# Four moves in the order of a hybrid block's kernel: memory values between the memory mixing, one decay product per score block, gates between memory keys, LRU weights first

## The chip, the cores and the metric

One Trainium2 chip, eight cores, one launch. Every core computes 64 of the 512 output rows and reads all weights itself; there is no exchange between cores. The time is that of the slowest core in device microseconds. One core has five engines with a queue each (TensorE, here PE; VectorE, DVE; ScalarE, ACT; GpSimd, POOL; SyncE, SP), which meet only at semaphores, and sixteen DMA engines that bring the weights from HBM into SBUF.

## The reference

```
def mixer_sublayer(h, mem, g_pre, w_in, ...):
    u = rms_norm(h, g_pre)
    z = u @ w_in
    y_a = rg_lru(causal_depthwise_conv(z[..., :D], conv_w, conv_b), w_r, b_r, w_i, b_i, lam)
    q, k, v = ...                                   # 8 heads of 128 out of z
    log_f = jax.nn.log_sigmoid(z[..., OFF_F:OFF_F + FOX_HEADS] + b_f)
    y_b = forgetting_attention(q, k, v, log_f)      # logits + c_q - c_k, c = cumsum(log_f), causal
    kv = rms_norm(mem, g_mem) @ w_mem_kv
    y_c = memory_attention(mq, mem_k, mem_v)        # 4 heads of 256 over 256 memory rows
    gates = jax.nn.sigmoid(z[..., OFF_GATE:...] + b_gate)
    merged = gates[0] * (y_a @ w_pa) + gates[1] * (y_b @ w_pb) + gates[2] * (y_c @ w_pc)
    return h + rms_norm(merged @ w_o, g_post)

def mlp_sublayer(h, g_pre, w_up, w_down, g_post):
    act = jnp.square(jax.nn.relu(rms_norm(h, g_pre) @ w_up))
    return h + rms_norm(act @ w_down, g_post)
```

x is 512 x 1024, mem 256 x 1024, the MLP 4096 wide, all in float32.

## The kernel before

Each core works on a window of 512 rows that ends with its own 64. The recurrence and the forgetting attention see the whole window, everything else the own rows. Weights come as slots of 1 MB (`raw0` to `raw17`, `stream`), four to a matrix of 1024 x 1024: q, mq (queries of the memory attention), gc, ga, gb (gates), wmk and wmv (keys and values of the memory), pa, pc, pb (branches), wk, wv, wo, up0 to up3, dn0 to dn3. The eight lru blocks have slots of 512 KB (`lru_raw`). K and V of both attentions are never formed: wk is applied to the queries (`fox_q`), the scores are products of `fox_q` with the transposed window `uT`, the probabilities mix the window's rows, and wv is applied to the result; with wmk, `memT`, mem_mix and wmv it is the same for the memory.

Two lists set the order. `SLOTS` numbers the slots; from it `assign` gives each its buffer and `LOAD_ORDER` the order of loads on SP's queue, and each load waits until its buffer is free. Ten buffers (`LATE_BUFFERS`) lie in room that other tensors hold at first; 8 and 9 are memory tensors until the last mem_mix (`mm_done` 4). `STEPS` is the order of all work; each engine walks it and emits what it has to do in each step. So a step's place in the list moves it on every engine at once, and nothing is reordered later.

A product of a weight slot with own rows (`half_gemm`, L922) has four matmuls of 512 columns in float32, which the trace counts as eight passes. Window products are split in a high and a low part in fp32r (`product`: L912, L913, L914), one pass each. wmk and wk (`by_halves`, L929) have 32 matmuls of 64 columns per slot, 64 passes. TensorE's other steps of interest: lru (L912 to L914), forget, turn (L951), mem_scores, mem_turn (L1085), mem_mix, decay (L1150, the running sum of the forget terms c: decay times the triangle `tri`, into bank 3), wmv (L990), nat_turn yc (L963, transposes of y_c), scores. DVE makes the low parts (L675), and in step decay it turns bank 3 into c_hi and c_lo; `c_ready` says so, and both wk0 and the first score block wait for it. In step nat yc DVE copies wmv's result to `nat`, behind its low parts of wk0.

A score block ends with these products, two for c over 8 rows of heads and one for the mask:

```
for part in (c_hi, c_lo):
    mm(dst, head_of_r[0:HEADS, i * P:(i + 1) * P], part[0:HEADS], start=False, stop=False)
mm(dst[:, T - OWN:T], pair[0:OWN], causal[0:OWN], start=False, stop=True).then_inc(fs_done, 1)
```

## Time and profile before

| | us |
|---|---|
| median of 2 runs (348.07 and 351.45) | 349.76 |
| profiled execution | 349.61 |
| its span, core 6, first to last instruction | 348.1 |
| spans of all cores | 337.3 to 348.1 |
| PE busy | 317.4 (91%) |
| DVE busy | 115.7 (33%) |
| ACT busy | 104.8 (30%) |
| DMA | 99.53 MB, mean 286 GB/s |

A pass of a matmul is put in the trace with a modelled end, so neighbours overlap: from start to start 0.23 us, where a row says 0.39. "Granted clock" is the share of TensorE's full clock in a stretch. Idle time that ends with a release carries the name of what released it; "issue" is idle time for which the profile shows nothing.

### The profile page before, as it was taken

The numbers are of one execution on the slowest core, as the hardware profiler recorded it, in microseconds if no ns is written. First come the engines' busy times: TensorE is split into PE (matmuls) and PEld (weight loads), VectorE is DVE, ScalarE is ACT, GpSimd is POOL, SyncE is SP. The second block draws the span as 40 slices with busy tenths as digits, with TensorE's granted clock in tenths as the row PEclk, the third lists the DMA queues.
The fourth block names the chain that finished last, engine by engine and source line by source line (L and its number), as shares of the span: only waits on it lengthen the run. The fifth ranks groups of instructions, "written<-read, shape, count | busy, mean of one in ns | idle before, by whom it ended". The sixth has DMA issues, their size and how long they took to land.

```text
span 348.1 us, 5225 instructions; the slowest of 8 cores (337.3 to 348.1 us)
## 1 busy us (share of the span) xinstructions
PE 317.4 (91%) x1960; PEld 181.4 (52%) x1960; DVE 115.7 (33%) x198; ACT 104.8 (30%) x167; POOL 27.6 (8%) x45
## 2 busy tenths in 40 slices
PE   2759999999999959999699999999978999999993
PEld 0535665556655556475577764888435433333330
DVE  0853645862845661413303328211012100000001
ACT  4731449857383740420302224101022000000001
POOL 2003002002020070004000021000000000000000
PEclk9999999999999997999989999999999988888886
DMA  7999999999954999799999609964999999999960
GB/s 187 316 346 333 300 292 361 340 328 347 331 187 133 307 306 339 205 289 322 287 368 340 253 2 293 302 250 121 304 329 340 325 355 333 344 346 347 344 256 30
DMA packets 15404, 99.53 MB, mean 286 GB/s; under 512 B 1866, under 2 KB 1994, under 8 KB 4500
## 3 DMA queue, kind: packets, MB, share of 16 engines
q1 hardware_dynamic: 13680, 94.12, 81.6%
q0 software_dynamic: 832, 2.38, 2.5%
q10 hardware_dynamic: 868, 2.71, 2.2%
q8 instruction: 16, 0.26, 0.3%
q14 instruction: 8, 0.07, 0.1%
HBM read 98.94 MB, written 0.26 MB: 285 GB/s over the span
## 4 chain that ended last, share of the span: by engine, by line
PE 81%; DVE 5%; DMA 5%; issue 4%; ACT 2%; SPq 1%; DVEq 0%; ACTq 0%
PE ps L922 35%; PE ps L912 11%; PE ps L913 10%; PE ps L914 10%; DMA lru_raw<-lru_w 5%; PE ps L929 3%; PE ps L1140 3%; PE ps L1112 2%; PE ps L990 2%; PE ps L963 2%; PE ps L1049 1%; PE ps L1180 1%; PE ps L1150 1%; DVE fox_pT L675 1%; ACT ps L514 1%
## 5 line engine op out<-in xcount | busy, mean ns | idle before, releaser
L922 PE MATMUL ps<-raw,own 128*64 128x512 f32 x160 | 39.1, 624 | 0.9 <-DMA raw<-stream 0.9
L922 PE MATMUL ps<-raw,hidden 128*64 128x512 f32 x128 | 34.4, 700 | 0.0
L922 PE MATMUL ps<-raw,u2T 128*64 128x512 f32 x128 | 33.4, 683 | 0.0
L912 PE MATMUL ps<-uT,lru_hi 128*128 128x512 f32 x64 | 25.8, 403 | 3.0 <-DVE uT L675 3.0
L761 DVE SCALAR_TENSOR_TENSOR xc<-ps,params,xc 128x511 f32<-128x511 f32 (+2 forms) x24 | 18.0, 748 | 27.8 <-ACT xc L577 26.0
L913 PE MATMUL ps<-uT,lru_hi 128*128 128x512 f32 x64 | 25.0, 390 | 0.0
L914 PE MATMUL ps<-uT,lru_lo 128*128 128x512 f32 x64 | 25.0, 390 | 0.0
L922 PEld LDWEIGHTS ps<-raw,own 128*64 128x64 f32 x160 | 10.7, 141 | 23.5 <-issue 23.4
L922 PEld LDWEIGHTS ps<-raw,hidden 128*64 128x64 f32 x128 | 10.4, 157 | 22.0 <-issue 22.0
L922 PEld LDWEIGHTS ps<-raw,u2T 128*64 128x64 f32 x128 | 10.0, 153 | 20.6 <-issue 20.5
L912 PEld LDWEIGHTS ps<-uT,lru_hi 128*128 128x128 f32 x64 | 12.0, 187 | 11.0 <-issue 8.7
L749 DVE TENSOR_SCALAR nat<-ps 128x512 f32<-128x512 f32 x4 | 2.8, 692 | 43.2 <-PE ps L922 43.2
L445 POOL TENSOR_TENSOR lru_x<-lru_x,lru_t 128x512 f32<-128x512 f32 x8 | 10.1, 1286 | 79.4 <-ACT lru_t L627 79.4
L666 ACT ACTIVATE hidden<-ps 128x512 f32<-128x512 f32 x4 | 2.4, 597 | 45.1 <-PE ps L963 45.1
L1140 PE MATMUL ps<-xc,wri_raw 128*128 128x512 f32 x32 | 15.0, 592 | 0.0
L912 PE MATMUL ps<-uT,fox_q 128*128 128x512 f32 x32 | 13.5, 422 | 0.9 <-ACT yc L541 0.9
L577 ACT ACTIVATE xc<-ps,params 128x512 f32<-128x512 f32 x8 | 6.2, 778 | 24.6 <-PE ps L914 24.5
L914 PEld LDWEIGHTS ps<-uT,lru_lo 128*128 128x128 f32 x64 | 12.0, 188 | 2.6
L709 DVE RECIPROCAL stat<-stat 128x1 f32<-128x1 f32 x3 | 0.5, 163 | 38.4 <-ACT stat L516 38.4
L913 PEld LDWEIGHTS ps<-uT,lru_hi 128*128 128x128 f32 x64 | 12.0, 188 | 2.3
L912 PE MATMUL ps<-fox_pT,u_hl 128*128 128x512 f32 x32 | 12.5, 392 | 0.7 <-DVE fox_pT L675 0.7
L914 PE MATMUL ps<-uT,fox_q 128*128 128x512 f32 x32 | 13.0, 406 | 0.0
(207 smaller groups left out, 508.0 us busy)
## 6 DMA issues: line engine op xcount, KB each, us to landing
raw<-stream SPq DMA_DIRECT2D x84, 1024.0 KB, 19.2
lru_raw<-lru_w ACTq DMA_DIRECT2D x5, 512.0 KB, 10.5
u<-x_win SPq DMA_DIRECT2D x4, 512.0 KB, 7.4
lru_raw<-lru_w SPq DMA_DIRECT2D x3, 512.0 KB, 18.6
wri_raw<-w_ri SPq DMA_DIRECT2D x1, 1024.0 KB, 20.6
mem_in<-mem SPq DMA_DIRECT2D x2, 512.0 KB, 38.8
gate<-b_gate POOLq DMA_DIRECT2D x6, 128.0 KB, 15.8
g_mem_all<-g_mem POOLq DMA_DIRECT2D x1, 512.0 KB, 12.4
```

What stands on the lines that cost most here:

```text
L445: G.tensor_tensor(lru_x[s][:], lru_x[s][:], lru_t[s][:], ALU.mult).then_inc(scan_in, 1)
L577: A(xc[i % 2][:], ps[:, 4 + i % 2], ACT.Identity, scale=cols[:, CW + CONV_W - 1, i:i + 1], bias=cols[:, CB, i:i + 1]).then_inc(xc_begun, 1)
L761: ins = V.scalar_tensor_tensor(out=xc[b % 2][:, s:T], in0=ps[:, 4 + b % 2, 0:T - s], scalar=cols[:, CW + CONV_W - 1 - s, b:b + 1], in1=xc[ ...
L912: mm(dst, lhs(0), rhs(0), start=start, stop=False)
L913: mm(dst, lhs(0), rhs(1), start=False, stop=False)
L914: return mm(dst, lhs(1), rhs(0), start=False, stop=stop)
L922: ins = mm(ps[h * OWN:(h + 1) * OWN, bank], rows_k[:, kk], raw[BUFFER[n]][:, c:c + HALF], start=first and kk == 0, stop=last and kk == 1)
L929: ins = mm(ps[m * OWN:(m + 1) * OWN, bank, k * OWN:(k + 1) * OWN], w[:, m * OWN:(m + 1) * OWN], rows_k, start=start, stop=stop)
L963: ins = nc.tensor.transpose(ps[:, bank, n * P:(n + 1) * P], src[:, j * P:(j + 1) * P], ident[:])
L990: ins = mm(ps[s * OWN:(s + 1) * OWN, WMV_BANK + h, 0:NM], mem_mixed[:, k, 2 * s + h], raw[BUFFER[number]][:, c:c + NM], start=k == 0, stop ...
L1112: ins = mm(ps[s * OWN:(s + 1) * OWN, S_BANK[i], 0:P], fox_mixed[:, k, e * OWN:(e + 1) * OWN], raw[BUFFER[number]][:, c:c + P], start=k == ...
L1140: ins = mm(ps[:, 6 + g], wri_raw[:, i, g], xc[i % 2][:], start=True, stop=True)
```

## The change

- Loads: lru_raw0 comes ahead of q0. In `STEPS`, q0 stands behind turn 3 and split 0, q1 beside lru 0, and q2 and q3 both beside lru 1; later blocks are as before.
- gb and wmk slots alternate throughout: gb0, wmk0, gb1, wmk1, gb2, wmk2, gb3, wmk3. pa0 stands ahead of mem_scores.
- wmv slots stand between the mem_mix steps, decay between wmv2 and wmv3. Buffers 8 and 9 are first given to later slots (pc2, pc3 for wk3, pc0), and GpSimd's late loads wait for pa3 instead of gb3.
- decay is a product of high and low parts in fp32r with `tri_r`, a cast of tri in a DVE step of its own, tri, ahead of mem_turn.
- c's high and low parts and the mask are rows of one operand `c_rows` with 128 rows (0 to 7, 32 to 39 and 64 to 127), and `head_of_r` has the matching rows: one product ends a score block. DVE zeroes c_rows, casts head_of over 128 rows and copies causal ahead of the rest.
- nat yc and nat_turn yc stand between wk0 and wk1; scores 0 no longer waits for yc's copy, scores 3 does.

```
-BESIDE = four("q")[2:] + four("mq") + four("gc") + four("ga")
-BESIDE_LRU = [BESIDE[b:b + 1] if b < 2 else BESIDE[2 * b - 2:2 * b] for b in range(KD)]
+BESIDE = four("q")[1:] + four("mq") + four("gc") + four("ga")
+BESIDE_LRU = [BESIDE[max(2 * b - 1, 0):2 * b + 1] for b in range(KD)]
...
-SLOTS += [("gb", 0), ("wmk", 0), ("gb", 1)] + four("wmk")[1:] + [("gb", 2)] + four("pa") + [("gb", 3)]
+SLOTS += [("gb", 0), ("wmk", 0), ("gb", 1), ("wmk", 1), ("gb", 2), ("wmk", 2), ("gb", 3), ("wmk", 3)] + four("pa")
...
-LATE_BUFFERS = {8: NUMBER["pa", 3] + 0.5, 9: NUMBER["pa", 3] + 0.5, 10: ...
+LATE_BUFFERS = {8: NUMBER["wmv", 1] + 0.5, 9: NUMBER["wmv", 1] + 0.5, 10: ...
...
-        key=lambda n: (SINCE[n], n))
+        key=lambda n: (SINCE[n], SLOTS[n] != ("lru", 0), n))
...
-STEPS += [("turn", 2), ("high_low", 1), ("q", 0), ("turn", 3), ("high_low", 2), ("split", 0), ("high_low", 3), ("params", 0)]
-STEPS += [("q", 1), ("split", 1)]
+STEPS += [("turn", 2), ("high_low", 1), ("turn", 3), ("split", 0), ("q", 0), ("high_low", 2), ("high_low", 3), ("params", 0), ("split", 1)]
...
@@ vector, step decay
                     dve.wait_ge(c_done, 1)
                     dve.wait_ge(fox_consts, 2)
-                    V.tensor_copy(head_of_r[h], head_of[h])
+                    V.tensor_scalar(c_rows[:], head_of[:], 0.0, None, ALU.mult)
+                    link(V.tensor_copy(head_of_r[:], head_of[:]))
+                    V.tensor_copy(c_rows[OWN:P, T - OWN:T], causal[OWN:P])
                     link(V.tensor_tensor(valid_row[h], ps[h, 3], valid_row[h], ALU.add))
-                    link(V.tensor_copy(c_hi[h], valid_row[h]))
-                    V.tensor_tensor(c_lo[h], valid_row[h], c_hi[h].bitcast(F32), ALU.subtract).then_inc(c_ready, 1)
+                    link(V.tensor_copy(c_rows[h], valid_row[h]))
+                    V.tensor_tensor(c_rows[32:32 + HEADS], valid_row[h], c_rows[h].bitcast(F32), ALU.subtract).then_inc(c_ready, 1)
+                elif name == "tri":
+                    dve.wait_ge(fox_consts, 1)
+                    V.tensor_copy(tri_r[:], tri[:]).then_inc(tri_ready, 1)
@@ tensor, step decay
-                        ins = mm(ps[0:HEADS, 3, t * P:T], decay[:, t], tri[:, 0:T - t * P], start=t == 0, stop=t == NT - 1)
+                        for w in range(2):
+                            ins = mm(ps[0:HEADS, 3, t * P:T], decay_hl[:, w, t], tri_r[:, 0:T - t * P],
+                                     start=t == 0 and w == 0, stop=t == NT - 1 and w == 1)
@@ tensor, step scores
-                    for part in (c_hi, c_lo):
-                        mm(dst, head_of_r[0:HEADS, i * P:(i + 1) * P], part[0:HEADS], start=False, stop=False)
-                    mm(dst[:, T - OWN:T], pair[0:OWN], causal[0:OWN], start=False, stop=True).then_inc(fs_done, 1)
+                    mm(dst, head_of_r[:, i * P:(i + 1) * P], c_rows[:], start=False, stop=True).then_inc(fs_done, 1)
```

PE's queue around the memory keys, where mqT products are wmk slots, `own` products gb slots and `ya` products pa slots. Before:

```order
L922 MATMUL ps<-raw_43,own 64x512 x4
L929 MATMUL ps<-mqT,raw_44 64x64 x32
L951 MATMUL ps<-ident,mem_in 128x128 x8
L922 MATMUL ps<-raw_45,own 64x512 x4
L929 MATMUL ps<-mqT,raw_46 64x64 x32
L929 MATMUL ps<-mqT,raw_47 64x64 x32
L929 MATMUL ps<-mqT,raw_48 64x64 x32
L922 MATMUL ps<-raw_49,own 64x512 x4
```

The same place of the changed kernel, up to the first pa slot, behind which the memory scores stand:

```order
L938 MATMUL ps<-raw_43,own 64x512 x4
L945 MATMUL ps<-mqT,raw_44 64x64 x32
L967 MATMUL ps<-ident,mem_in 128x128 x8
L938 MATMUL ps<-raw_45,own 64x512 x4
L945 MATMUL ps<-mqT,raw_46 64x64 x32
L938 MATMUL ps<-raw_47,own 64x512 x4
L945 MATMUL ps<-mqT,raw_48 64x64 x32
L938 MATMUL ps<-raw_49,own 64x512 x4
L945 MATMUL ps<-mqT,raw_50 64x64 x32
L938 MATMUL ps<-raw_43,ya 64x512 x4
```

Two gb slots moved in between wmk slots, and one pa slot ahead of the scores.

PE's queue from decay to the scores, where `mem_mixed` products are wmv slots, `qT` products wk slots and the transposes of nat are yc's. Before, from the last gb slot on:

```order
L922 MATMUL ps<-raw_46,own 64x512 x4
L1150 MATMUL ps<-tri,decay 8x512
L1150 MATMUL ps<-tri,decay 8x384
L1150 MATMUL ps<-tri,decay 8x256
L1150 MATMUL ps<-tri,decay 8x128
L990 MATMUL ps<-raw_47,mem_mixed 64x256 x8
L990 MATMUL ps<-raw_48,mem_mixed 64x256 x8
L990 MATMUL ps<-raw_49,mem_mixed 64x256 x8
L990 MATMUL ps<-raw_50,mem_mixed 64x256 x8
L929 MATMUL ps<-qT,raw_43 64x64 x32
L929 MATMUL ps<-qT,raw_44 64x64 x32
L963 MATMUL ps<-ident,nat_77 128x128 x4
```

The changed kernel, from the third wmv slot on:

```order
L1006 MATMUL ps<-raw_49,mem_mixed 64x256 x8
L1167 MATMUL ps<-tri_r,decay_hl 8x512 x2
L1167 MATMUL ps<-tri_r,decay_hl 8x384 x2
L1167 MATMUL ps<-tri_r,decay_hl 8x256 x2
L1167 MATMUL ps<-tri_r,decay_hl 8x128 x2
L1006 MATMUL ps<-raw_50,mem_mixed 64x256 x8
L945 MATMUL ps<-qT,raw_43 64x64 x32
L979 MATMUL ps<-ident,nat_77 128x128 x4
L945 MATMUL ps<-qT,raw_44 64x64 x32
```

One wmv slot instead of four stands between decay and wk0, and yc's transposes stand ahead of wk1.

DVE's queue from the softmax of the memory to the low part of wk0 in the changed kernel:

```order
L684 TENSOR_TENSOR mem_hl<-mem_in,mem_hl 128x1024 x2
L900 CAST tri_r<-tri 128x512
L684 TENSOR_TENSOR mem_pT<-ps,mem_pT 128x512
L733 SCALAR_TENSOR_TENSOR merged<-gate,ps 128x512
L726 TENSOR_TENSOR gate<-gate,ps 128x512
L889 TENSOR_SCALAR valid_row<-valid_row 8x512
L892 TENSOR_SCALAR c_rows<-head_of 128x512
L893 CAST head_of_r<-head_of 128x512
L894 CAST c_rows<-causal 64x64
L895 TENSOR_TENSOR valid_row<-ps,valid_row 8x512
L896 CAST c_rows<-valid_row 8x512
L897 TENSOR_TENSOR c_rows<-valid_row,c_rows 8x512
```

The cast of tri stands ahead of mem_pT's low part, and three operations over 64 or 128 rows ahead of the sum that reads bank 3.

## Rows read from the trace of the kernel before

**Rows 1.** The page: busy time of PE, and the queue that brings instructions.
```profile
PE 317.4 (91%) x1960; PEld 181.4 (52%) x1960; DVE 115.7 (33%) x198; ACT 104.8 (30%) x167; POOL 27.6 (8%) x45
...
q8 instruction: 16, 0.26, 0.3%
```

**Rows 2.** Spans and granted clocks of two cores.
```profile
core 1: 337.3 us, clock 0.992
...
core 6: 348.1 us, clock 0.943
```

**Rows 3.** Timeline of core 6, 13 to 26 us (start, us, engine, line, op, idle before).
```profile
16.80 2.35 DVE L675 TENSOR_TENSOR uT<-ps,uT 128x1024 fp32r<-128x1024 f32 x2
...
19.23 1.94 PE L922 MATMUL ps<-raw,own 128*64 128x512 f32 x8 [0.88 <-DMA raw<-stream]
...
20.49 1.06 ACT L483 ACTIVATE lru_hi<-lru_raw 128x1024 fp32r<-128x1024 f32 x1 [3.51 <-DMA lru_raw<-lru_w]
...
24.16 0.47 PE L912 MATMUL ps<-uT,lru_hi 128*128 128x512 f32 x1 [2.99 <-DVE uT L675]
```

**Rows 4.** Timeline of PE on core 6, 104 to 176 us.
```profile
130.10 1.12 PE L929 MATMUL ps<-mqT,raw 128*64 128x64 f32 x16 [3.49 <-issue]
131.01 3.63 PE L922 MATMUL ps<-raw,own 128*64 128x512 f32 x8
...
141.03 5.37 PE L922 MATMUL ps<-raw,ya 128*64 128x512 f32 x24
...
156.59 2.32 PE L1150 MATMUL ps<-tri,decay 128*8 128x512 f32 x8
158.84 7.13 PE L990 MATMUL ps<-raw,mem_mixed 128*64 128x256 f32 x64
165.80 3.90 PE L929 MATMUL ps<-qT,raw 128*64 128x64 f32 x128
170.08 0.41 PE L963 MATMUL ps<-ident,nat 128*128 128x128 f32 x2 [0.38 <-DVE nat L799]
172.50 0.38 PE L963 MATMUL ps<-ident,nat 128*128 128x128 f32 x2 [2.02 <-issue]
173.82 0.77 PE L912 MATMUL ps<-uT,fox_q 128*128 128x512 f32 x1 [0.94 <-ACT yc L541]
...
174.81 0.63 PE L914 MATMUL ps<-uT,fox_q 128*128 128x512 f32 x1
```

**Rows 5.** Core 6 between the two breaks: matmuls and loads (x), PE's clock.
```profile
130.10:172.45 42.35, 40.01 (x366) 26.14 (x367) 13.87 (x27) 9.52 (x17) 4.01 (x7) 0.93 0.94 288
```

**Rows 6.** Timeline of PE on core 1, the first break and the gb slot behind it.
```profile
128.34 0.69 PE L929 MATMUL ps<-mqT,raw 128*64 128x64 f32 x16 [2.61 <-issue]
128.86 1.89 PE L922 MATMUL ps<-raw,own 128*64 128x512 f32 x8
```

**Rows 7.** Timeline of DVE on core 6, 104 to 216 us.
```profile
144.33 2.36 DVE L675 TENSOR_TENSOR mem_hl<-mem_in,mem_hl 128x1024 fp32r<-128x1024 f32 x2
...
159.09 0.41 DVE L881 CAST head_of_r<-head_of 8x512 fp32r<-8x512 f32 x1 [1.23 <-PE ps L1150]
...
160.73 0.68 DVE L884 TENSOR_TENSOR c_lo<-valid_row,c_hi 8x512 fp32r<-8x512 f32 x1
```

**Rows 8.** DMA, core 6, 127.4 to 127.8 us and 169.9 to 170.3 us.
```profile
q8 instruction: 1, 0.02, 15.6%
...
q8 instruction: 1, 0.02, 18.2%
```

**Rows 9.** Core 0 in the last stage: stretch, busy PE, PEld, DVE, ACT, POOL, clock, DMA.
```profile
272.00:336.00 64.00, 57.79 (x269) 19.33 (x267) 2.77 (x4) 2.47 (x5) 0.00 (x0) 1.00 0.98 349
```

**Rows 10.** Timeline of PE on core 6, end of the first score block.
```profile
180.50 0.39 PE L914 MATMUL ps<-uT,fox_q 128*128 128x512 f32 x1
180.82 0.49 PE L1180 MATMUL ps<-c_hi,head_of_r 8*128 8x512 f32 x1
...
181.84 2.08 PE L929 MATMUL ps<-qT,raw 128*64 128x64 f32 x64
```

More of the change, by code:

```diff
@@ L92 @@
 SINCE.update(LRU_SINCE)
-LOAD_ORDER = sorted((n for n in range(len(SLOTS)) if n not in LRU_SLOTS[LRU_RAWS:]), key=lambda n: (SINCE[n], n))
+LOAD_ORDER = sorted((n for n in range(len(SLOTS)) if n not in LRU_SLOTS[LRU_RAWS:]), key=lambda n: (SINCE[n], SLOTS[n] != ("lru", 0), n))
 RAW_BUFS = 1 + max(BUFFER.values())
@@ L133 @@
 STEPS += [("turn", 4), ("high_low", 4), ("lru_gates", KD - 1), ("gb", 0), ("wmk", 0), ("mem_q", 0), ("turn", 5), ("roots", 3), ("gb", 1)]
-STEPS += [("wmk", 1), ("mem_q", 1), ("high_low", 5), ("wmk", 2), ("states", 3), ("wmk", 3), ("mem_q", 2), ("mem_q", 3), ("gb", 2)]
-STEPS += [("mem_scores", 0)] + four("pa")[:3] + [("mem_hl", 0), ("mem_hl", 1), ("mem_turn", 0), ("pa", 3), ("branch", "pa")]
-STEPS += [("mem_mix", i) for i in range(4)] + [("gb", 3), ("gate", "gb"), ("decay", 0)] + four("wmv") + [("wk", 0), ("nat", "yc")]
-STEPS += [("wk", 1), ("nat_turn", "yc"), ("scores", 0), ("wk", 2), ("scores", 1), ("wk", 3), ("scores", 2), ("scores", 3)]
+STEPS += [("wmk", 1), ("mem_q", 1), ("high_low", 5), ("gb", 2), ("wmk", 2), ("states", 3), ("gb", 3), ("wmk", 3), ("mem_q", 2), ("mem_q", 3)]
+STEPS += [("pa", 0), ("mem_scores", 0)] + four("pa")[1:3] + [("mem_hl", 0), ("mem_hl", 1), ("tri", 0), ("mem_turn", 0), ("pa", 3)]
+STEPS += [("branch", "pa"), ("gate", "gb"), ("mem_mix", 0), ("mem_mix", 1), ("wmv", 0), ("mem_mix", 2), ("wmv", 1), ("mem_mix", 3), ("wmv", 2)]
+STEPS += [("decay", 0), ("wmv", 3), ("wk", 0), ("nat", "yc"), ("nat_turn", "yc"), ("wk", 1), ("scores", 0), ("wk", 2), ("scores", 1)]
+STEPS += [("wk", 3), ("scores", 2), ("scores", 3)]
 STEPS += four("pc")[:2] + [("u_hl", j) for j in range(NT)]
@@ L236, in build_program @@
         tri = at("tri", PR, [T])
+        tri_r = at("tri_r", PR, [T], F32R)
         head_of = at("head_of", XCT + 2, [T])
@@ L239, in build_program @@
         valid_row = at("valid_row", RR, [T])
-        c_hi = at("c_hi", XCT, [T], F32R)
-        c_lo = at("c_lo", RR, [T], F32R)
+        c_rows = at("c_rows", XCT, [T], F32R)
         f_row = at("f_row", XCT, [T])
@@ L277, in build_program @@
         decay = at("decay", CONST + 4.1875, [NT, HEADS])
+        decay_hl = at("decay_hl", CONST + 1.5, [2, NT, HEADS], F32R)
         slope = at("slope", CONST + 4.3125, [2, KD])
@@ L455, in _ @@
                                     channel_multiplier=-1).then_inc(fox_consts, 1)
-                    link(G.memset(head_of[0:HEADS], 1.0))
-                    link(G.affine_select(out=head_of[0:HEADS], in_=head_of[0:HEADS], compare_op=ALU.is_ge, fill=0.0,
-                                         base=0, pattern=[[1, T]], channel_multiplier=-OWN))
-                    G.affine_select(out=head_of[0:HEADS], in_=head_of[0:HEADS], compare_op=ALU.is_ge, fill=0.0,
-                                    base=OWN - 1, pattern=[[-1, T]], channel_multiplier=OWN).then_inc(fox_consts, 1)
+                    pool.wait_ge(fox_consts, 1)
+                    for j in range(4):
+                        link(G.tensor_copy(head_of[OWN:P, j * P:(j + 1) * P], pair[OWN:P]))
+                    link(G.memset(head_of[0:OWN], 1.0))
+                    for rows_at in (slice(0, 32), slice(32, OWN)):
+                        link(G.affine_select(out=head_of[rows_at], in_=head_of[rows_at], compare_op=ALU.is_ge, fill=0.0,
+                                             base=0, pattern=[[1, T]], channel_multiplier=-OWN))
+                        ins = G.affine_select(out=head_of[rows_at], in_=head_of[rows_at], compare_op=ALU.is_ge, fill=0.0,
+                                              base=OWN - 1, pattern=[[-1, T]], channel_multiplier=OWN)
+                        if rows_at.start == 0:
+                            link(ins)
+                        else:
+                            ins.then_inc(fox_consts, 1)
                 elif name == "u_hl" and i == NT - 1:
@@ L1173, in _ @@
                         pe.wait_ge(nat_ready, 3)
+                    elif i == 3:
                         pe.wait_ge(nat_used, 3)
```

20 lines of the change are left out of this document (11 added, 9 removed).

## The prediction

> **What bounds the kernel now.** The busy shares come first: TensorE works 317.4 us of 348.1 [rows 1]. The table by core and die says how far that can be trusted: core 6 took 348.1 us at a granted clock of 0.943, core 1 of the same program 337.3 us at 0.992 [rows 2]. So part of core 6's time is TensorE at its lower level. Then TensorE's own rows in order of time, to see where it stands still. It does so at the start, hardly at all from 24 to 106 us, and then in three places. At 24.16 us it has waited 2.99 us for VectorE [rows 3]. At 130.10 us it resumes after 3.49 us that nothing in the profile explains ("issue"), in the middle of a w_mk slot, with 16 of its 64 passes to go and no semaphore wait in the code there; at 172.50 us the same again, 2.02 us, between the second and third of four transposes; around it 0.38 us for nat and 0.94 us for yc [rows 4]. After 238 us the stretch is one stream of weights: core 0 has its DMA engines busy for 0.98 of 272 to 336 us while its TensorE idles 6 us [rows 9]. Those loads wait for buffers that the attention mixing frees before 238 us, so what is saved ahead of that point moves the end by as much, whether DMA or TensorE sets the last stage. The sum is made on core 6's profiled execution (349.61 us, span 348.1), 0.15 us under the median of the two runs, 349.76 us.
>
> **The two breaks.** The instruction queue brought 16 packets of 0.26 MB in all, 16 KB each [rows 1]; TensorE has 1960 matmuls and 1960 weight loads, and with 237 semaphore waits that I count in the program some 4157 instructions, or 260 a packet. From the end of the first break to the second lie 366 matmuls and 367 loads [rows 5] and 35 waits: 768, three times 256. So I read both breaks as TensorE at the end of a block of 256 whose successor had not come. The last 256 instructions before the first break are nearly all loads and passes of 64 columns, 0.030 us a pair (3.90 us for 128 [rows 4]): they began at 122.8 us and were through at 126.6. The packet then in flight starts at 127.4 to 127.8 us [rows 8], and TensorE resumes at 130.10: 7.3 us after the block began. At the second, the block began at 165.9 us, its packet starts at 169.9 to 170.3 [rows 8], work resumes at 172.50: 6.6 us. A block that lasts under some 7 us therefore leaves a wait while the stream is dense.
>
> The Trainium skill, Runtime: NRT & Kernel Launch, section Instruction fetch mechanics, also has 16 KiB blocks of 256 instructions, but gives TensorE room for 2048 instructions and calls the crossing of a boundary "mostly hidden"; by that the two breaks would be something else, and the gb slots would hide nothing. The trace shows three packets over exactly 768 instructions, which speaks for the blocks but not for eight of them held ahead.
>
> **gb between the wmk slots.** The instruction count ahead of this place is unchanged, so the block still begins three quarters through the second w_mk slot. Now it holds 0.45 us of that slot, a gb slot of 1.87, a w_mk slot of 1.9, gb again 1.87 and 0.86 us of the last: 6.95 us. Against 7.3 that leaves a wait of 0.4: **-3.1 us**. After the break the next eight matmuls took 3.4 us (131.22 to 134.63) and 5 small ones 0.09 us more each; on core 1 the same eight take 1.89 us [rows 4, 6]. That is the clock at its lower level after the standstill (clock 1.2 instead of 2.4 GHz), 1.5 + 0.5 = **-2.0 us** if it goes with the break; core 1 never paid it.
>
> **The start.** lru_raw0 now follows x_win directly, with the 2 MB of q0 and q1 behind it. At 274 GB/s, the mean of the first 24 us, those are 7 us, so it lands near 13.5 us instead of 20.4 [rows 3]. VectorE then sets the start: the low parts of three x tiles at 1.2 us each and that of lru_raw0, 1.2 us, one behind the other from 16.80 us, end at 21.5, so the first lru product starts at 21.7 instead of 24.16. But q1 (1.87 us) is taken out from ahead of it and stands behind: **-0.6 us**. On a core that starts the lru products earlier before, such as core 1, it is about zero.
>
> **pa0 ahead of the memory scores.** It fills the wait for mem_q_lo, but leaves two pa slots instead of three to cover the softmax. VectorE's mem_hl parts run 144.33 to 146.69 us; tri's cast (0.4 us, the cast of 8x512 that the trace has) stands behind them, then mem_pT's low part of 0.69. That ends at 147.9. TensorE, with two pa slots (3.6), the transposes (0.6) and pa3 (1.87) from 141.03 on, is there at 147.1 [rows 4, 7]: a new wait of **+0.9 us**. Bounds: 0 and 1.4.
>
> **w_mv alternating, and decay.** The same 64 w_mv and 48 memory matmuls. A change of the kind of matmul costs some 0.1 us (0.32 us from a uT product to c_hi, against the 0.23 between two of a kind [rows 10]), four more changes: +0.4. decay's eight fp32 passes cost 2.25 us [rows 4]; eight fp32r ones at 0.23, 0.17, 0.12 and 0.11 us, twice each, 1.3: -0.9. Together **-0.5 us**. Waits for mm_ready are covered by a w_mv slot of 7.06/4 = 1.77 us [rows 4] against one copy of ACT's.
>
> **A new wait at wk0.** wk0 waits for c_ready, as before, since VectorE reads bank 3. Before, four w_mv slots (7.06 us) covered the 2.5 us from decay's end at 158.91 to c_lo's at 161.41 [rows 4, 7]. Now one slot of 1.77 us does, and VectorE has 128-row work in between: zeroing c_rows 0.45, casting head_of_r over 128 rows 0.1 more, the causal copy 0.15, one more link 0.1. About 3.4 us less 1.77: **+1.6 us**. Behind it are queued all of TensorE's wk, scores and everything after. Bounds: +0.7 (the old chain) and +2.2.
>
> **yc's transposes after wk0.** nat is copied by VectorE behind wk0's low parts, so the transposes can begin 4.2 us after wk0's start (165.84 to 170.08) wherever they stand. wk1 now follows them instead of filling that time: wk0 1.95, wait 2.2, transposes 0.44, wk1 2.0, and ACT's copy of yc is off the path. Scores start 6.9 us after wk0 instead of 8.0 (173.82) [rows 4]. The block boundary now falls near the end of wk1, 6.3 us after wk0's start, so the break of 2.02 us shrinks to 0.3 and its place is taken by the wait for nat: **-1.0 us**; on core 1, whose second break is shorter, about zero.
>
> **One product per score block.** From the last uT product to wk2 it was 1.34 us for the product itself and four short passes [rows 10]; now one 512-column pass on all 128 rows, at the 0.23 us spacing, twice 0.23 and some 0.1: 0.55. Four blocks: **-3.2 us**, all on the path. Bounds -2 and -3.2. VectorE's two extra operations for decay_hl lie at some 35 us beside lru products.
>
> **At nothing** I cost the loads: TensorE waited once in 348 us for a streamed slot, 0.88 us for q1 [rows 3], so pc2 and pc3 in the late buffers, which now are held until the last memory product, keep a lead of tens of microseconds; if it is gone, each slot is 3 us. POOL's longer way to head_of begins at 126.8 us and is needed at 157; its late loads start with pa3 instead of gb3, away from the packet of the second break.
>
> **Sum** on core 6: -3.1 - 2.0 - 0.6 + 0.9 - 0.5 + 1.6 - 1.0 - 3.2 = -7.9. Core 1's terms give -2.2 (its break was 2.61 [rows 6]) + 0.9 - 0.5 + 1.6 - 3.2 = -3.4. The time is that of the slowest core, and its clock is not settled by the first break alone: TensorE gets new standstills, at 147 us and from wk0 to yc, which may lower the clock as the old ones did. I take a value between, nearer to core 6, since the slowest cores are those that paid for the clock, **-6.3 us**, so 343.5 us.
>
> **Rivals.** (1) The breaks are not what I say, or the packet still comes late. Then the gb slots bring nothing, 3.1 and 2.0 us stay: -7.9 + 5.1 = -2.8, or 347.0 us. For it: the margin is 0.4 us in 7.3, and a denser stream can hold a packet longer. Against: three packets to 768 instructions. (2) Slower: the wait for c_ready and the wait for nat, 3.8 us of standstill within 8, put the clock at its lower level for the scores. Each uT product then lasts 0.63 instead of 0.39 us in the rows, 0.43 instead of 0.23 from start to start; core 6 paid that for 7 [rows 4, 10]. The point from which it decides is 6.3/0.2 = 32 of the 97 products; if all 97 pay it is 19 us, and half of them give 349.76 - 6.3 + 9.7 = 353.2 us. Against: on every core the clock was back within one score block. (3) The clock holds: core 6's whole sum and the last stage without the lower clock, -9 us, 341 us or a little under.
>
> **How the numbers follow.** Forecast 343.5 us, chance 0.62, with its own range 341 to 346; rival 1 0.15 at 347.0; rival 2 0.05; rival 3 and a quieter last stage 0.18 at 340 to 341. Two in ten are left out by 339.5 to 348. Two per cent, about what a measurement of this kernel can tell from no change, is 7.0 us, or 342.8: faster than that are rival 3 and a good third of the forecast, 0.18 + 0.24 = 0.42; slower than 356.8 only the upper part of rival 2, 0.03; within, 0.55.
>
> **What would show it.** The break in the last w_mk slot under 1 us; decay's rows at 1.3 us; a wait of about 1.6 us ahead of wk0 put down to VectorE's c_rows, and one of 2.2 us ahead of yc's transposes put down to nat; 0.9 us ahead of the first memory product; the first lru product at 21.7 us; score blocks of 7.9 instead of 8.72 us. I am wrong if the break keeps 2 us or more, if the new waits exceed 6 us together, or if uT products stay at 0.43 us beyond the first score block.

## The result, and the profile after

The changed kernel takes **344.93 us** (median of 11 runs) against 349.38 us of the kernel before (10 runs): a ratio of **0.9862**, 95% interval 0.9821 to 0.9903. That is 1.4% faster: under two per cent, but the interval excludes no change. The forecast was 343.5 us. In some executions, whatever the kernel, the cores of one half of the chip (0 to 3, or 4 to 7) are granted a lower clock and take longer; the ratios leave these out, where too few others remained (e1_keys_in_a_row, e10_changed_again, e12_changed_shifted) there is no ratio, and the profiles of the kernel before (cores 4 to 7), e10_changed_again, e11_before_shifted and e12_changed_shifted fell in such executions.

The profiled execution took 347.81 us, 2.9 us above the median; its span is 346.2 us on core 0. Spans and granted clocks of its cores:

```profile
core 0: 346.2 us, clock 0.940
core 1: 341.5 us, clock 0.953
...
core 6: 340.3 us, clock 0.943
```

Before, core 1 had 337.3 us at 0.992 and core 6 348.1 us at 0.943 [rows 2]. The span of core 6 fell by 7.8 us, that of core 1 rose by 4.2: stages have to be compared one by one. The next table has the time between two landmarks in TensorE's queue: the median of the eight cores, and the range.

| stretch | before | after |
|---|---|---|
| start to the first lru product | 23.75 (23.3 to 24.2) | 22.2 (21.6 to 23.4) |
| to the first transposes of mem | 88.2 (87.5 to 89.1) | 90.25 (89.5 to 94.7) |
| to the first memory product | 34.6 (34.2 to 37.0) | 33.5 (all) |
| to wk0 | 17.0 (all) | 16.7 (all) |
| to the first score product | 7.7 (6.9 to 8.0) | 7.9 (6.9 to 8.4) |
| to the first attention mixing product | 42.9 (40.9 to 43.6) | 37.5 (37.5 to 38.0) |
| to wo | 41.0 | 41.0 |
| to the first w_up pass | 15.1 (one core 16.5) | 16.8 (16.5 to 16.8) |
| to the end | 74.9 (71.0 to 76.0) | 75.6 (74.7 to 76.1) |

The third row now contains gb3 (1.9 us), which stood behind the memory products before. The median of the cores' ends went from 346.1 to 341.6 us. On cores 0 to 3 alone, whose mean clock was 0.976 to 0.995 before, the mixing row fell from 42.1 to 37.8 us and the last row grew from 72.5 to 75.6; on cores 4 to 7 the last row was 75.7 to 76.0 before and stayed. PE's timeline on core 0 around the memory keys, the place of the first break [rows 4, 6]:

```profile
126.44 2.03 PE L945 MATMUL ps<-mqT,raw 128*64 128x64 f32 x64
128.31 1.89 PE L938 MATMUL ps<-raw,own 128*64 128x512 f32 x8
130.03 2.04 PE L945 MATMUL ps<-mqT,raw 128*64 128x64 f32 x64
...
133.61 2.04 PE L945 MATMUL ps<-mqT,raw 128*64 128x64 f32 x64
```

Nothing stands still here and no slot takes more than its full-clock time, on any core: the break of 2.2 to 3.5 us is gone, and with it the clock that core 6 lost. From the memory mixing to the scores, same core:

```profile
150.41 0.36 PE L928 MATMUL ps<-mem_pT,mem_hl 128*128 128x256 f32 x1 [0.74 <-DVE mem_pT L684]
...
162.34 1.32 PE L1167 MATMUL ps<-tri_r,decay_hl 128*8 128x512 f32 x8
167.15 2.08 PE L945 MATMUL ps<-qT,raw 128*64 128x64 f32 x64 [1.60 <-DVE c_rows L897]
171.46 0.63 PE L979 MATMUL ps<-ident,nat 128*128 128x128 f32 x4 [2.23 <-DVE nat L808]
172.02 3.50 PE L945 MATMUL ps<-qT,raw 128*64 128x64 f32 x64
```

Here are the three waits that were forecast (0.74, 1.60 and 2.23 us), decay in 1.32 us where 2.32 stood [rows 4], and a w_k slot of 64 passes that takes 3.50 us instead of 2.08: the clock after the standstill. The end of a score block on core 6, which had four rows [rows 10] and has one:

```profile
182.93 0.39 PE L930 MATMUL ps<-uT,fox_q 128*128 128x512 f32 x1
183.15 0.39 PE L1198 MATMUL ps<-c_rows,head_of_r 128*128 128x512 f32 x1
183.47 2.09 PE L945 MATMUL ps<-qT,raw 128*64 128x64 f32 x64
```

From the last uT product to the wk slot it is 0.54 us instead of 1.34. That is 3.2 us for four blocks, and the row of the table fell by 5.4: before, the first score products came right behind a standstill, and on six of the eight cores 6 to 13 of them ran at the lower clock, on core 0 for instance:

```profile
173.09 0.77 PE L912 MATMUL ps<-uT,fox_q 128*128 128x512 f32 x1 [0.94 <-ACT yc L541]
173.65 0.63 PE L913 MATMUL ps<-uT,fox_q 128*128 128x512 f32 x1
```

In the changed kernel at most two do, on cores 1 and 3, for 0.5 us. What nobody had on the list is in the list of waits of PE on core 0 (total us, times, longest):

```profile
PE ps L1071 <- ACT f_row L571: 2.4, 1, 2.4
PE ps L979 <- DVE nat L808: 2.2, 1, 2.2
```

L1071 transposes the forget gate's row, right behind the first lru block. ScalarE's own timeline on core 0 says why it is late:

```profile
28.45 0.78 ACT L586 ACTIVATE xc<-ps,params 128x512 f32<-128x512 f32 x1 [6.04 <-PE ps L930]
34.24 1.06 ACT L492 ACTIVATE lru_hi<-lru_raw 128x1024 fp32r<-128x1024 f32 x1 [5.00 <-DMA lru_raw<-lru_w]
35.20 0.57 ACT L571 ACTIVATE f_row<-ps 16x512 f32<-16x512 f32 x1
```

In the kernel before, on the same core:

```profile
33.03 1.06 ACT L483 ACTIVATE lru_hi<-lru_raw 128x1024 fp32r<-128x1024 f32 x1 [0.64 <-DMA lru_raw<-lru_w]
35.25 0.59 ACT L562 ACTIVATE f_row<-ps 16x512 f32<-16x512 f32 x1 [1.16 <-PE ps L1049]
```

The copy that TensorE wants (L571) stands behind the cast of the third lru block, and that waits 5.00 us for its load. The first lru product of this core had moved forward by 1.6 us (23.80 to 22.23), and the load had not: the cast starts 1.2 us later than before. TensorE's wait is 0.3 to 2.4 us on seven of the cores.

### The profile page after: what moved, and what is told of

Read it like the earlier page. It is cut to its first block, busy times and chain, and to the rows that moved or that the text cites. A ratio compares the mean times of both kernels' runs of the same rounds, so it can differ in the third digit from the quotient of the medians.

```text
span 346.2 us, 5223 instructions; the slowest of 8 cores (340.3 to 346.2 us)
## 1 busy us (share of the span) xinstructions
PE 319.2 (92%) x1948; PEld 183.6 (53%) x1948; DVE 116.4 (34%) x203; ACT 105.0 (30%) x167; POOL 30.6 (9%) x51
## 4 chain that ended last, share of the span: by engine, by line
PE 77%; DMA 7%; DVE 7%; issue 3%; ACT 2%; SPq 2%; DVEq 0%; ACTq 0%
PE ps L938 33%; PE ps L928 10%; PE ps L929 9%; PE ps L930 9%; DMA lru_raw<-lru_w 7%; PE ps L945 4%; PE ps L1156 3%; PE ps L1128 2%; PE ps L1006 2%; PE ps L979 2%; SPq L384 1%; DVE fox_pT L684 1%; ACT ps L523 1%; DVE xc L770 1%; SPq L387 0%
## 5 line engine op out<-in xcount | busy, mean ns | idle before, releaser
L928 PE MATMUL ps<-uT,lru_hi 128*128 128x512 f32 x64 | 27.1, 423 | 0.0
L929 PE MATMUL ps<-uT,lru_hi 128*128 128x512 f32 x64 | 26.1, 408 | 0.0
L930 PE MATMUL ps<-uT,lru_lo 128*128 128x512 f32 x64 | 25.9, 405 | 0.0
L928 PEld LDWEIGHTS ps<-uT,lru_hi 128*128 128x128 f32 x64 | 12.7, 198 | 9.0 <-issue 6.4
L930 PEld LDWEIGHTS ps<-uT,lru_lo 128*128 128x128 f32 x64 | 12.7, 199 | 2.9
L929 PEld LDWEIGHTS ps<-uT,lru_hi 128*128 128x128 f32 x64 | 12.7, 199 | 2.5
L928 PE MATMUL ps<-uT,fox_q 128*128 128x512 f32 x32 | 12.9, 402 | 0.0
L930 PE MATMUL ps<-uT,fox_q 128*128 128x512 f32 x32 | 12.5, 390 | 0.0
```

The lines of the kernel that those rows point to most:

```text
L928: mm(dst, lhs(0), rhs(0), start=start, stop=False)
L929: mm(dst, lhs(0), rhs(1), start=False, stop=False)
L930: return mm(dst, lhs(1), rhs(0), start=False, stop=stop)
```

## The experiments

### The breaks: are they instruction blocks?

**e1_keys_in_a_row** puts the last three w_mk slots side by side again in the changed kernel.

```
-... ("gb", 1), ("wmk", 1), ("gb", 2), ("wmk", 2), ("gb", 3), ("wmk", 3)] + four("pa")
+... ("gb", 1)] + four("wmk")[1:] + [("gb", 2), ("gb", 3)] + four("pa")
```

> The changed kernel with the last three w_mk slots in one row again and gb2 and gb3 behind them. The count of instructions is unchanged. If TensorE waits for its next block of 256 instructions, a break of 2.5 to 3.5 us that nothing releases comes back in the last w_mk slot, with 16 to 18 of its 64 passes to go, the stretch from the transposes of mem to the first memory product grows from 33.5 to 36 to 37 us, and the kernel takes 3 to 4 us more than the changed one, some 348.5 us. Rival, by which the gb slots hide nothing and the gain of that stretch came from pa0 and the order around it: no break above 0.5 us, the stretch stays within 0.5 us of 33.5, the time within 1 us of the changed kernel's.

The break is back with 16 passes to go on all eight cores, 1.57 to 2.75 us. PE on core 3:

```profile
122.80 5.30 PE L945 MATMUL ps<-mqT,raw 128*64 128x64 f32 x176
130.49 0.71 PE L945 MATMUL ps<-mqT,raw 128*64 128x64 f32 x16 [2.39 <-issue]
```

It is somewhat shorter than the 2.5 to 3.5 us expected. The stretch from mem's transposes to the first memory product takes 34.9 to 37.5 us (seven cores of eight 35.7 or more) instead of 33.5. So the gb slots hide it, and nothing else in the change does. The four timed executions scatter from 345.68 to 356.41 us, so the run gives no price in total time.

**e7_row_shifted** adds 64 instructions to that kernel, far ahead, where TensorE waits for VectorE:

```
+                for _ in range(16 if n == 3 else 0):
+                    mm(ps[:, FILL_BANK, 0:8], ident[:], ident[:, 0:8], start=True, stop=True)
                 pe.wait_ge(normed, n + 1)
```

> The kernel of e1_keys_in_a_row with 16 small matmuls more (float32, 8 columns, 32 passes, result unused) ahead of the fourth turn of the window, where TensorE waits 1.7 us for VectorE anyway: 64 instructions more ahead of everything behind it. Blocks of 256: the break in the last w_mk slot comes 32 passes earlier, with 48 to 50 of 64 passes to go, and is as long as in e1_keys_in_a_row; the residual break of 0.3 to 0.7 us in wk1 goes, since the block that holds wk0 now begins at decay and lasts some 10 us. Rival, a break tied to the place (the slot's weights, mqT, a bank): it stays with 16 to 18 passes to go. Time within 1 us of e1_keys_in_a_row under both.

```profile
122.69 4.37 PE L945 MATMUL ps<-mqT,raw 128*64 128x64 f32 x144
128.90 1.62 PE L945 MATMUL ps<-mqT,raw 128*64 128x64 f32 x48 [1.84 <-issue]
```

On core 3 above and on six others the break comes with exactly 48 passes to go, 32 passes earlier for 64 instructions more. Nothing tied to the slot, its weights or a bank could move it so. Two expectations missed: the break is shorter (0.48 to 1.84 us) and absent on core 1, and the inserted passes cost far more than the wait that was to cover them. Each loads 128 columns of `ident`, and the 32 took 3.64 us on core 3 and 6.83 us at the lower clock on core 1. Ratio to the kernel before 0.9958 (0.9934 to 0.9981).

**e11_before_shifted** does the same to the unchanged kernel before, with tiny stationary operands:

```
+                for _ in range(16 if n == 3 else 0):
+                    mm(ps[0:8, FILL_BANK, 0:8], ident[:, 0:8], ident[:, 0:8], start=True, stop=True)
```

> The kernel before with nothing changed but 16 tiny float32 matmuls (8 columns, 32 passes, result unused) ahead of the fourth turn of the window. By the blocks of 256 instructions the break in the last w_mk slot stays, but with 48 of its 64 passes to go instead of 16, as in e7_row_shifted; the second break, between the transposes behind wk1, goes, since its block now begins inside the last w_mv slot: the scores start 1.5 to 2 us earlier behind wk0, at 5.5 to 6 us instead of 7 to 8. Ratio to the kernel before 0.992 to 0.998. Rival: both breaks stay where they are and the kernel is the same or up to 1 us slower, by the 0.96 us that the passes take.

PE on core 1, the place of the first break and that of the second:

```profile
120.70 4.37 PE L929 MATMUL ps<-mqT,raw 128*64 128x64 f32 x144
125.87 1.83 PE L929 MATMUL ps<-mqT,raw 128*64 128x64 f32 x48 [0.80 <-issue]
...
163.67 4.09 PE L929 MATMUL ps<-qT,raw 128*64 128x64 f32 x128
167.95 0.72 PE L965 MATMUL ps<-ident,nat 128*128 128x128 f32 x4 [0.19 <-DVE nat L799]
```

The first break moved by 32 passes (seven cores, 0.24 to 1.33 us) and the second, 2.02 us in rows 4, is gone: from wk0 to the scores 5.9 to 6.2 us on all eight cores instead of 6.9 to 8.0. The kernel before became 1% faster, **0.9905** (0.9869 to 0.9941), by 16 matmuls whose result nobody uses. That is somewhat more than expected. The shorter first break does not explain it: TensorE then waits 0.9 to 2.6 us for mem_q_lo, and the stretch with the break takes 35.0 us (median) as against 34.6. The stretch of the scores, without a standstill shortly ahead of it, takes 41.7 us instead of 42.9.

The DMA view ties the break to the queue that brings instructions. Core 1 of this run, 122.9 to 123.3 us:

```profile
q8 instruction: 1, 0.02, 19.0%
```

TensorE resumes at 125.87, 2.8 us after this packet's start. Over e1, e7, e8, e11 and the kernel before there are 46 such breaks (all but a few remnants under 0.45 us), and 45 of them end 2.2 to 2.9 us (one 3.4) after the start of a packet of this queue, also where the break was moved. How long the packet takes to start is not constant: in the kernel before some 4.8 us after the block's first instruction on core 6, here some 1.9. What sets this delay, and so why the shifted breaks are shorter, stays open.

### One product per score block

**e2_three_products** gives the changed kernel the three products and their preparations back.

```
-                    mm(dst, head_of_r[:, i * P:(i + 1) * P], c_rows[:], start=False, stop=True).then_inc(fs_done, 1)
+                    for part in (c_hi, c_lo):
+                        mm(dst, head_of_r[0:HEADS, i * P:(i + 1) * P], part[0:HEADS], start=False, stop=False)
+                    mm(dst[:, T - OWN:T], pair[0:OWN], causal[0:OWN], start=False, stop=True).then_inc(fs_done, 1)
```

> The changed kernel with the end of a score block as before: two products over 8 rows for c and one for the mask, and VectorE's and GpSimd's preparations as before too. If the short passes cost what the prediction says, the stretch from the first score product to the first product of the attention mixing grows by 3.2 us, from 37.7 to 40.9, on every core that keeps its clock; the wait ahead of wk0 shrinks from 1.6 to 0.7 or 0.8 us; together some +2.4 us on the changed kernel. Rival: what the scores gained is clock that happened to hold, then the stretch stays at 37.7 to 38.5 us at full clock and the kernel gets faster by the 0.9 us at wk0.

```profile
174.15 0.39 PE L921 MATMUL ps<-uT,fox_q 128*128 128x512 f32 x1
174.47 0.49 PE L1190 MATMUL ps<-c_hi,head_of_r 8*128 8x512 f32 x1
174.81 0.39 PE L1190 MATMUL ps<-c_lo,head_of_r 8*128 8x512 f32 x1
175.13 0.43 PE L1191 MATMUL ps<-causal,pair 64*128 64x64 f32 x2
175.49 2.08 PE L936 MATMUL ps<-qT,raw 128*64 128x64 f32 x64
```

From the first score product to the mixing it takes 40.9 us on all eight cores, against 37.5 at full clock: 3.4 us, 0.2 more than forecast. The wait ahead of wk0 is 0.9 us instead of 1.6, so the stretch there is 0.7 us shorter (16.0), though the one to the first memory product is 0.5 longer (34.0). On seven cores pa0 now waits 0.55 to 0.65 us for VectorE's ya, which it did not in the changed kernel, on core 2 for instance:

```profile
133.84 1.94 PE L929 MATMUL ps<-raw,ya 128*64 128x512 f32 x8 [0.55 <-DVE ya L874]
```

Two operations of VectorE ahead of ya take 0.3 us longer each on that core; why is not shown. Ratio 0.9940 (0.9908 to 0.9973) against 0.9862 of the changed kernel, which ran on another chip; e3_start_as_before below, which ran on this one, has 0.9863. That is 2.7 us, more than half of the gain by the medians.

### The start

**e3_start_as_before** undoes the move of lru_raw0, q0 and q1.

```
-STEPS += [("turn", 2), ("high_low", 1), ("turn", 3), ("split", 0), ("q", 0), ("high_low", 2), ("high_low", 3), ("params", 0), ("split", 1)]
+STEPS += [("turn", 2), ("high_low", 1), ("q", 0), ("turn", 3), ("high_low", 2), ("split", 0), ("high_low", 3), ("params", 0)]
+STEPS += [("q", 1), ("split", 1)]
```

> The changed kernel with the start as before: q0 and q1 loaded ahead of the first lru block and computed ahead of it, q2 beside lru 0 and q3 beside lru 1. The first lru product starts at 23.5 to 24 us instead of 22.2. Mine: the wait of the forget gate's transposes for ScalarE's copy goes, since the load of the third lru block is no longer late against ScalarE's walk, so the first transposes of mem start at 112.0 instead of 112.9 us and the kernel is 0 to 1 us faster than the changed one. Rival, the prediction's own term: the new start is worth 0.6 us, so this is 0.6 us slower or more.

The first lru product starts at 23.4 to 24.6 us, mem's transposes at 112.5 (median) against 112.9, the wait for f_row is gone on seven cores (0.63 us on core 2), and the ratio is 0.9863 (0.9827 to 0.9898), the same as with the change. So the new start was worth nothing as it stood; whether it is 0.4 us worse, as the medians of mem's transposes have it, cannot be told from the times.

**e5_forget_first** leaves the new start and swaps two steps, so that ScalarE copies the gate's row before it waits for the third lru block:

```
-    STEPS += [("split", _b + 2)] if _b + 2 < KD else []
-    STEPS += [("forget", 0)] if _b == 0 else [("lru_gates", _b - 1)]
+    STEPS += [("forget", 0)] if _b == 0 else []
+    STEPS += [("split", _b + 2)] if _b + 2 < KD else []
+    STEPS += [("lru_gates", _b - 1)] if _b else []
```

> The changed kernel with ScalarE's copy of the forget gate's row ahead of its cast of the third lru block instead of behind it. If the wait of the forget gate's transposes is that the cast stands ahead and waits for the block's load, the wait (0.3 to 2.4 us by core) falls to 0.7 us or less on every core, and from the first lru product to the first transposes of mem it takes 89.2 us or less instead of 89.5 to 94.7. Rival: the copy itself is late (0.5 us behind the product and a table switch), and the wait stays at 0.4 us and over. The kernel is 0.5 to 1 us faster, or the same.

ScalarE on core 0 now, the same three operations:

```profile
28.43 0.78 ACT L587 ACTIVATE xc<-ps,params 128x512 f32<-128x512 f32 x1 [5.97 <-PE ps L931]
31.76 0.59 ACT L572 ACTIVATE f_row<-ps 16x512 f32<-16x512 f32 x1 [2.55 <-PE ps L1066]
33.08 1.06 ACT L493 ACTIVATE lru_hi<-lru_raw 128x1024 fp32r<-128x1024 f32 x1 [0.74 <-DMA lru_raw<-lru_w]
```

The wait is gone on every core, and from the first lru product to mem's transposes it is 89.2 to 89.5 us on all of them instead of 89.5 to 94.7. Mem's transposes start at 111.5 (median), 0.6 us ahead of before: this is the 0.6 us that the prediction had for the start. Ratio 0.9733 (0.9655 to 0.9812). Against 0.9862 that would be 4.5 us, where 0.5 to 1 was expected and the stretches ahead of the memory products show 1.4. The changed kernel did not run on this chip, so how much of the rest is the edit and how much the chip stays open.

### The new waits

**e4_chains** moves VectorE's preparations of c_rows ahead of its wait for decay, and the cast of tri behind mem_pT's low part.

```
-                    dve.wait_ge(c_done, 1)
                     dve.wait_ge(fox_consts, 2)
                     V.tensor_scalar(c_rows[:], head_of[:], 0.0, None, ALU.mult)
                     link(V.tensor_copy(head_of_r[:], head_of[:]))
-                    V.tensor_copy(c_rows[OWN:P, T - OWN:T], causal[OWN:P])
+                    link(V.tensor_copy(c_rows[OWN:P, T - OWN:T], causal[OWN:P]))
+                    dve.wait_ge(c_done, 1)
...
-... ("tri", 0), ("mem_turn", 0), ("pa", 3)]
+... ("mem_turn", 0), ("pa", 3), ("tri", 0)]
```

> The changed kernel with VectorE's preparations for c_rows (the zeroing, the cast of head_of, the copy of causal) ahead of its wait for decay's product instead of behind it, and the cast of tri behind mem_pT's low part instead of ahead of it. If the two waits are VectorE's chain and nothing else, the wait ahead of wk0 falls by the three operations, 0.43 + 0.42 + 0.19 = 1.04 us, from 1.60 to 0.6, and the one ahead of the first memory product by the cast, 0.4 us, from 0.75 to 0.35; the kernel is 1.4 us faster than the changed one. Rival: something else is late behind them (wk0's slot, the copy of pa's branch), and the stretches shrink by less than half of that.

PE on core 3:

```profile
145.58 0.36 PE L928 MATMUL ps<-mem_pT,mem_hl 128*128 128x256 f32 x1 [0.41 <-DVE mem_pT L684]
...
161.16 2.08 PE L945 MATMUL ps<-qT,raw 128*64 128x64 f32 x64 [0.46 <-DVE c_rows L897]
165.83 0.63 PE L979 MATMUL ps<-ident,nat 128*128 128x128 f32 x4 [2.58 <-DVE nat L808]
```

1.14 and 0.33 us are gone, the one a little more and the other a little less than expected; 0.35 us came back as a longer wait for nat. Ratio 0.9794 (0.9715 to 0.9873), on the chip of e5_forget_first.

**e8_no_waits** is e4_chains and e5_forget_first with one step moved, so that VectorE copies nat ahead of its low parts of wk0:

```
-... ("wmv", 3), ("wk", 0), ("nat", "yc"), ("nat_turn", "yc"), ("wk", 1), ...
+... ("wmv", 3), ("nat", "yc"), ("wk", 0), ("nat_turn", "yc"), ("wk", 1), ...
```

> The edits of e4_chains and e5_forget_first, and VectorE's copy of yc's rows to nat ahead of its low parts of wk0 instead of behind them, so that the 2.23 us wait ahead of yc's transposes has no cause. The block of 256 instructions that begins with wk0 then lasts 4.6 us instead of 6.3. Blocks: the 2.23 us come back as a break of 2 to 2.7 us in wk1 with 2 of its 64 passes to go, so from wk0 to the first score product it stays at 7 to 8 us, and only the 1.4 us of e4_chains and the forget gate's wait are gained. Rival: no break there, 5.2 us from wk0 to the scores, 2 us faster again.

PE on core 0:

```profile
160.29 2.09 PE L946 MATMUL ps<-qT,raw 128*64 128x64 f32 x64 [0.46 <-DVE c_rows L898]
162.31 0.66 PE L980 MATMUL ps<-ident,nat 128*128 128x128 f32 x4
162.90 2.08 PE L946 MATMUL ps<-qT,raw 128*64 128x64 f32 x62
167.30 0.27 PE L946 MATMUL ps<-qT,raw 128*64 128x64 f32 x2 [2.33 <-issue]
...
167.99 0.63 PE L930 MATMUL ps<-uT,fox_q 128*128 128x512 f32 x1
```

The wait of 2.23 us for nat is gone, and in its place stands a break of 2.05 to 2.60 us, on all eight cores, with exactly two passes to go, where the count of instructions had put it. The last row shows its second cost: 0.63 us for a uT product instead of 0.39, TensorE at its lower clock after the standstill, which makes the scores 39.0 to 39.1 us instead of 37.5 on seven of the cores. Ratio 0.9756 (0.9681 to 0.9831). On the same chip e5_forget_first alone takes 339.32 us and this kernel 340.43: the other two edits bring nothing while the break stands.

**e9_no_waits_shifted** is that kernel with the 16 tiny matmuls of e11_before_shifted.

> The kernel of e8_no_waits with 16 tiny float32 matmuls (8 rows of result, 8 columns, unused; 32 passes) ahead of the fourth turn of the window, which shifts every later block boundary by 64 instructions: the block that held wk0 and wk1 now begins at decay and ends in the middle of wk1, some 7 us of work, and the next holds half of wk1 and the first score block. If e8_no_waits has its break there, it is at most 0.5 us here, the scores start 5.2 to 5.8 us after wk0, and the kernel is some 2 us faster than e8_no_waits, a ratio to the kernel before of 0.972 to 0.976. The passes themselves cost 0.5 to 1 us at the start if they are not covered by the wait there. Rival: the break has another cause and stays.

**e13_shifted_again** is the same kernel on another chip, in five rounds.

> The kernel of e9_no_waits_shifted once more, on whatever chip it gets, for a narrower interval. Expected: a ratio of 0.963 to 0.970 to the kernel before; 4.6 us from wk0 to the first score product on every core again if the break's absence belongs to the order of the instructions and not to that execution; rival, a break of over 1 us on some cores and a ratio over 0.975.

PE on core 0 of e13_shifted_again:

```profile
159.64 2.09 PE L946 MATMUL ps<-qT,raw 128*64 128x64 f32 x64 [0.46 <-DVE c_rows L898]
161.65 0.66 PE L982 MATMUL ps<-ident,nat 128*128 128x128 f32 x4
162.24 2.08 PE L946 MATMUL ps<-qT,raw 128*64 128x64 f32 x64
164.26 0.50 PE L929 MATMUL ps<-uT,fox_q 128*128 128x512 f32 x1
```

No break: 4.6 us from wk0 to the scores on seven of the eight cores of either execution and 4.8 or 4.9 on the eighth, and the scores 37.5 everywhere. Ratio **0.9633** (0.9567 to 0.9698) and **0.9674** (0.9600 to 0.9747), 335.91 and 337.14 us: this version beats both kernels, by 3.3 to 3.7% the kernel before. On one chip it is 4.5 us under e8_no_waits; the break's 2.1 to 2.6 us and the 1.6 us of clock in the scores make up 4 of them. It is more than e9_no_waits_shifted was expected to bring (5.2 to 5.8 us from wk0 to the scores, a ratio of 0.972 to 0.976): no rest of the break was left, and the clock of the scores was not in the expectation.

**e12_changed_shifted** and **e10_changed_again** ask whether the tiny matmuls help by themselves, and what belongs to the changed kernel and what to one execution. The first is the changed kernel with the 16 tiny matmuls, the second the changed kernel unedited.

> The changed kernel with the same 16 tiny matmuls. Blocks: the changed kernel has no break left but 0.3 us at the end of wk1, because its new waits ahead of wk0 and yc's transposes stretch that block, so the shift alone brings nothing: within 1 us of e10_changed_again, and the 2 to 2.6 us between e8_no_waits and e9_no_waits_shifted came from the break, not from the passes. Rival: the tiny matmuls help by themselves, as cover for the clock in the wait ahead of the fourth turn (q0 took 1.94 instead of 3.6 us behind them), and this is 2 us faster or more.

> The changed kernel as it is, beside e11_before_shifted and e12_changed_shifted on one chip, since the earlier experiments stood beside the kernel before alone. Expected 0.986 of the kernel before, as first measured; every core with 33.5 us from the transposes of mem to the first memory product. It also shows whether the last stage at the lower clock on all eight cores, as in its first profile, belongs to the kernel (then again 75 to 76 us from the first w_up pass on, on every core) or to that execution (then 71 to 75 on most).

Medians 353.15 and 351.65 us, beside 354.85 of the kernel before on that chip, which is slower for all kernels. From wk0 to the scores it is 6.9 to 8.4 us in both, so the shift alone brings nothing there; by the medians it is 1.5 us slower rather than within 1 us, which these runs cannot separate from scatter. They show no sign of the 2 us of the rival, but without a ratio they do not exclude it by time. By the traces, q0 did take 1.9 to 2.1 us on six cores behind the tiny matmuls instead of 2.5 to 3.7, and the first lru product starts 0.4 us earlier (21.7 against 22.15, medians), since on those cores VectorE was the later one; the wait for f_row, up to 5.0 us, then took more than that. In e10_changed_again the 33.5 us were 34.9 to 35.4, against my expectation, without a break: slots at a lower clock. The last stage on cores 1 and 6 of e10_changed_again, and first on core 0 of the changed kernel's first profile (stretch, busy PE, PEld, DVE, ACT, POOL, clock, DMA, GB/s):

```profile
272.00:336.00 64.00, 64.00 (x254) 20.58 (x252) 2.77 (x4) 2.39 (x4) 0.00 (x0) 0.83 0.95 333
```

```profile
272.00:336.00 64.00, 60.73 (x260) 19.94 (x256) 3.85 (x7) 3.34 (x7) 0.00 (x0) 0.91 0.90 311
...
272.00:336.00 64.00, 64.00 (x276) 21.63 (x274) 2.80 (x5) 3.15 (x6) 0.00 (x0) 0.90 1.00 342
```

So the clock of 0.81 to 0.83 there, on all eight cores of the first profile after, belongs to that execution: the same kernel had 0.90 to 0.92 in e10_changed_again, and 70.4 to 74.6 us instead of 74.7 to 76.1. The kernel before had 0.82 or 0.83 there on cores 4 to 7 of its profile and 0.97 to 1.00 on the other four. Where the clock holds, the weights set the pace; the waits of PE on core 0 of e13_shifted_again begin with

```profile
PE ps L939 <- DMA raw<-stream: 9.0, 8, 1.8
```

## Why the prediction was right, and where it was not

The forecast, 343.5 us, lies 1.4 us under the measured 344.93 (by ratios 0.982 against 0.986), inside the range: -6.3 us forecast, -4.45 measured. The -6.3 was no sum but a value chosen between core 6's -7.9 and core 1's -3.4. That it came so near is in part luck: some terms were too large and others too small, and three effects of the clock that no term holds, -2.0 us in the scores, +1.7 at wo and +0.7 in the last stage, nearly cancel.

- **The two breaks**: right in mechanism. They are ends of blocks of 256 instructions; e1, e7, e8 and e11 bring the break back, move it by the instructions inserted, turn a wait into it, and remove it. By size, the first went altogether (3.5 us on core 6) rather than down to 0.4; the block there lasts 7.2 us by the rows instead of 6.95. That a block of some 7 us is the limit is not general: in e11_before_shifted, core 1 resumes 4.7 us after its block began. The Trainium skill, Runtime: NRT & Kernel Launch, section Instruction fetch mechanics, calls the crossing "mostly hidden". These traces agree for the block of 7.2 us, which shows no break, and not for the two short ones of the kernel before (3.8 and 4.6 us), where 2.2 to 3.5 and 0.9 to 2.0 us showed. Rival 1 is out.
- **The clock after the first break**: gone with it, as said, on core 6; cores 0, 5 and 7 had paid 1.2 to 1.4 us of it in the next slot, the other four nothing.
- **The start**: -0.6 us forecast, +0.7 measured (medians of mem's transposes, 112.1 and 112.9). The first lru product does start 1.5 us earlier (22.2; the forecast 21.7 had q0 at 1.87 us, and it took 2.9 to 3.7 behind the standstills there). The failed step is the one from there to "-0.6 us", by which everything behind moves forward too: nothing in the working asked what ScalarE does next, and L571 stands behind the cast that waits for a load. e5 shows the wait as the cause and -0.6 without it.
- **pa0 ahead of the scores**: +0.9 forecast, 0.74 measured; e4 confirms the cast of tri's share. What pa0 fills was priced at nothing, rightly on core 6; on cores 1 to 4 the memory scores had waited 0.8 to 1.2 us for mem_q_lo, on core 1 for instance:

```profile
131.52 0.36 PE L912 MATMUL ps<-memT,mem_q_hi_all 128*128 128x256 f32 x1 [0.78 <-DVE mem_q_lo_half L675]
```

- **w_mv alternating and decay**: decay 1.32 us as forecast. A change of matmul kind costs more than the 0.1 us assumed: from wk0's stretch, 17.0 - 1.9 for gb3 - 1.0 for decay + 1.6 for the wait gives 15.7, and it is 16.7, so 1.0 us is left for the switches rather than 0.4.
- **The wait ahead of wk0**: 1.6 forecast, 1.60 measured; e4 splits it into three operations in front and the chain.
- **yc's transposes**: -1.0 forecast; from wk0 to the scores +0.2 measured. The wait for nat is the 2.2 us forecast, and the break shrank to 0.3 or nothing. Missing from the term is the clock, twice. wk1 behind that wait took 3.1 to 3.6 us on five cores and 2.1 on the others (which start the scores 6.9 to 7.5 us after wk0). But the wk slot stands between the standstill and the scores, and the score products that six cores had run at the lower clock before now ran at full clock: of the 5.4 us that the scores' stretch lost, 3.4 are the one product and 2.0 this. That the move caused the 2.0 is argued from the order of the rows and from e8_no_waits, where a break close ahead of the scores brings 1.6 us of it back. This is rival 2 in small: the standstills do lower the clock, but mostly within the wk slot, and 0.5 us of it reached the score products of cores 1 and 3.
- **One product per block**: -3.2 forecast, -3.4 measured by e2, just beyond its bound.
- **New waits**: "more than 6 us together" was a sign of being wrong. With the unforeseen one for f_row they are 6.9 us on core 0 and 6.6 on core 4, 4.6 to 5.9 on the others.
- **At nothing**: right for the loads and GpSimd; no slot was waited for ahead of the last stage.
- **What lay behind**: wo took 8.5 to 8.8 us instead of 7.1, and the last stage 0.7 us more by the medians, in the first profile: the clock again. The prediction let the gain pass through undiminished. e13 says that it does pass: on core 0 its attention mixing starts at 201.8 us, 13 us ahead of the median before (214.8), and its cores end at 330.1 to 332.9 us against 337.3 to 348.1. The 1.7 us at wo came and went from core to core in all runs, also of the kernel before, and cores that paid them mostly had a shorter last stage (e10: 70.4 to 73.2 us after 16.8, 72.2 to 74.6 after 15.1), as a stage that waits for its weights would; that reading is argued, not shown. What sets the clock there stays open.
